# Branch B of a four-branch decoder layer: the exponents of six blocks on GpSimd instead of VectorE

**Profiler page.** The page is one execution under the profiler, slowest core; times in us unless marked ns, Lnnn a source line. Parts: engine busy times, 40 slices in busy tenths (PEclk is TensorE's granted clock), DMA queues, the critical chain, the costliest instruction groups (busy, mean ns, idle before and its releaser), DMA issues.

```text
span 1156.1 us, 23105 instructions
## 1 busy us (share of the span) xinstructions
PE 1072.9 (93%) x9924; PEld 833.6 (72%) x9924; DVE 629.2 (54%) x1033; ACT 327.6 (28%) x527; POOL 361.5 (31%) x347
## 2 busy tenths in 40 slices
PE   1799999989889999999999999999989889999997
PEld 1577786767667777777777787777777767887885
DVE  5773943785463433444443118569999676423544
ACT  4615213311322122122131034144354341001311
POOL 0442543221356222222221233342222138662000
PEclk9999999899999999999999999999999999999999
DMA  9411111110101011011110121111111017412221
GB/s 381 150 37 37 46 55 46 57 35 23 33 25 39 25 34 39 26 32 39 34 35 23 38 64 37 37 56 34 39 34 38 26 31 259 142 37 92 73 91 54
DMA packets 80101, 70.27 MB, mean 61 GB/s; under 512 B 4096, under 2 KB 72960, under 8 KB 78976
## 3 DMA queue, kind: packets, MB, share of 16 engines
q1 hardware_dynamic: 74528, 49.34, 13.7%
q10 hardware_dynamic: 5472, 19.47, 4.6%
HBM read 64.60 MB, written 4.19 MB: 60 GB/s over the span
## 4 chain that ended last, share of the span: by engine, by line
PE 72%; DVE 21%; ACT 3%; DMA 2%; issue 2%; SPq 0%; POOL 0%; DVEq 0%; ACTq 0%
PE bank L553 46%; PE bank L969 8%; PE bank L599 6%; DMA slots<-in_w_mod 1%; DVE slots L1899 1%; DVE slots L1727 1%; DVE slots L1477 1%; DVE slots L1530 1%; DVE slots L1633 1%; PE bank L788 1%; DVE stage L1873 1%; DVE stage L1631 1%; PE bank L784 1%; DMA slots<-in_x 1%; DVE stage L1867 1%
## 5 line engine op out<-in xcount | busy, mean ns | idle before, releaser
L553 PE MATMUL bank<-hn_hi,w_hi 128*128 128x512 f32 x944 | 390.8, 414 | 8.4 <-ACT slots L1038 3.1
L553 PE MATMUL bank<-hn_lo,w_hi 128*128 128x512 f32 x944 | 370.6, 393 | 0.0
L553 PE MATMUL bank<-hn_hi,w_lo 128*128 128x512 f32 x944 | 369.8, 392 | 0.0
L465 POOL CAST w_hi<-w_raw 128x512 fp32r<-128x512 f32 x118 | 82.3, 697 | 650.6 <-PE bank L553 614.8
L553 PEld LDWEIGHTS bank<-hn_hi,w_hi 128*128 128x128 f32 x944 | 178.3, 189 | 54.4 <-issue 7.6
L553 PEld LDWEIGHTS bank<-hn_hi,w_lo 128*128 128x128 f32 x944 | 178.5, 189 | 39.3
L553 PEld LDWEIGHTS bank<-hn_lo,w_hi 128*128 128x128 f32 x944 | 178.9, 189 | 33.8 <-issue 1.7
L467 POOL TENSOR_TENSOR w_lo<-w_raw,w_hi 128x512 fp32r<-128x512 f32 x118 | 161.0, 1364 | 9.4
L1060 ACT ACTIVATE stage<-bank 128x512 f32<-128x512 f32 x64 | 38.3, 598 | 219.3 <-PE bank L553 183.3
L1038 ACT ACTIVATE slots<-bank 128x512 f32<-128x512 f32 x50 | 29.9, 598 | 159.8 <-PE bank L553 159.5
L1631 DVE TENSOR_TENSOR stage<-stage,bank 128x512 f32<-128x512 f32 x48 | 33.0, 687 | 65.4 <-PE bank L599 63.8
(11 more groups left out here) (308 smaller groups left out, 1471.6 us busy)
## 6 DMA issues: line engine op xcount, KB each, us to landing
w_raw<-in_w_in SPq DMA_DIRECT2D x118, 256.0 KB, 2.9
slots<-in_w_mod SPq DMA_DIRECT2D x8, 1024.0 KB, 8.5
slots<-in_x SPq DMA_DIRECT2D x8, 512.0 KB, 7.7
w_branch<-in_w_branch SPq DMA_DIRECT2D x32, 128.0 KB, 2.9
slots<-in_w_mod ACTq DMA_DIRECT2D x8, 512.0 KB, 4.8
slots<-in_w_out ACTq DMA_DIRECT2D x8, 512.0 KB, 5.7
xr<-in_x ACTq DMA_DIRECT2D x8, 512.0 KB, 3.6
out<-xr ACTq DMA_DIRECT2D x8, 512.0 KB, 2.7
```

What stands on the lines that cost most here:

```text
L465: nc.gpsimd.tensor_copy(w_hi[p][:, :, :], w_raw[p][:, :, :]).then_inc(s_w_hi_ready, 1)
L553: last = mm(o, w[p][:, k4, :], h[:, k, n * HALF:(n + 1) * HALF], start=(p == 0 and k4 == 0 and q == 0), stop=(p == 1 and k4 == 3 and q == 2))
```

**Timings so far.**

| what | us |
| --- | --- |
| three runs, median (lowest to highest) | 1161.91 (1161.1 to 1162.35) |
| profiled execution, its own time | 1158.29 |
| its span in the trace | 1156.1 |
| TensorE busy | 1072.9 (93%) |
| VectorE busy | 629.2 (54%) |
| GpSimd busy | 361.5 (31%) |
| ScalarE busy | 327.6 (28%) |
| one 128x128 exponent subtraction on VectorE with GpSimd idle | 0.29 |
| ScalarE's wait for VectorE ahead of its last four score copies (843.62) | 0.84 |

**Task.**

```python
k = (1.0 - lb) * jax.nn.sigmoid(-f_pre)
log_f = jnp.log1p(-k)
def step(S, inp):
    q_c, k_c, v_c, lf_c = inp
    b = jnp.cumsum(lf_c, axis=2)
    rel = jnp.where(causal, b[:, :, :, None, :] - b[:, :, None, :, :], -jnp.inf)
    scores = jnp.sum(q_c[:, :, :, None, :] * k_c[:, :, None, :, :] * jnp.exp(rel), -1)
    o = (jnp.einsum('bhts,bhsv->bhtv', scores, v_c)
         + jnp.einsum('bhtk,bhkv->bhtv', q_c * jnp.exp(b), S))
    b_end = b[:, :, -1:, :]
    S = (jnp.exp(b_end)[:, :, 0, :, None] * S
         + jnp.einsum('bhsk,bhsv->bhkv', k_c * jnp.exp(b_end - b), v_c))
    return S, o
```

**Change tried.** The exponents of blocks 2 to 7 are computed on GpSimd, by the same operations without a wait between them, after the splits of one merge tile each (the tiles counted 18 to 23). GpSimd waits first for the scores of the block that used the buffer last. VectorE keeps blocks 0 and 1.

```diff
@@ GpSimd @@
+            def exponents(i):
+                b, zd = pair(14)[:, :, i * P:(i + 1) * P], dz[i % 2]
+                pool.wait_ge(s_b_scores_done, i - 1)
+                for li, hl in enumerate(LEVELS):
+                    nb = 64 // hl
+                    bb = b.rearrange("p j (n s) -> p j n s", s=2 * hl)
+                    zz = zd[:, li, :, :].rearrange("p j (n s) -> p j n s", s=2 * hl)
+                    mid = bb[:, :, :, hl - 1:hl].to_broadcast([P, 2, nb, hl])
+                    nc.gpsimd.tensor_tensor(zz[:, :, :, 0:hl], mid, bb[:, :, :, 0:hl], ALU.subtract)
+                    nc.gpsimd.tensor_tensor(zz[:, :, :, hl:2 * hl], bb[:, :, :, hl:2 * hl], mid, ALU.subtract)
+                nc.gpsimd.tensor_copy(zd[:, 7, :, :], b)
+                nc.gpsimd.tensor_tensor(zd[:, 8, :, :], b[:, :, P - 1:P].to_broadcast([P, 2, P]), b, ALU.subtract)\
+                    .then_inc(s_b_d_ready, 1)
...
                     merge += 1
+                    if 18 <= merge < 24:
+                        exponents(merge - 16)
@@ VectorE @@
-                if i + 2 < NT:
-                    exponents(i + 2)
                 if i + 1 < NT:
                     merge()
```

**Predicted.** VectorE, busy nearly all of each 20.4 us block, would give way to a loop through GpSimd, ScalarE and TensorE: 16.0 us plus 9.5 of exponents, 25.5, 5 us more, 30 us over six blocks; 1193 us, range 1179 to 1216.

**Outcome.** Slower: a run takes 1.8% more time than it did.

With the exponents of six blocks on GpSimd the kernel takes 1180.91 us (median of four runs, 1178.27 to 1187.75) against 1161.51 us (four runs, 1159.69 to 1162.35): ratio 1.0178, 95% interval 1.0133 to 1.0223. The profiled execution after took 1187.75 us, the longest of its four, so the trace shows more loss than the median: its span is 1185.8 us against 1156.1.

A forecast was written before the change was run, and what follows sets the result against it.

The forecast's parts named there:

- VectorE loses 7 us a block and TensorE alone would need 2 us less: Six blocks of branch B: moving the exponents frees about 7 us of VectorE; TensorE alone would need some 2 us less.
- A period of 16.0 us plus E, the exponents: Loop through one branch B block: splits 3.2 us, exponents, table load, Exp and copies 6.8, TensorE 6.0; period 25.5 us.
- E: GpSimd's time for one block's exponents, on the loop: about 9.5 us; under 4.4 us needed to gain.
- may cost a little: TensorE idles longer per block of branch B, which may cost a little of its clock; no size given.
- The size without collisions: GpSimd's exponents in one block: fourteen 128-element operations of about 0.43 us, one of 256 and a copy, about 7.2 us.
- the 2 to 3 us added for collisions of the two engines: GpSimd's exponents in each block: VectorE and GpSimd hinder each other, 2 to 3 us more.

**Why the prediction was right, and where its terms were off.**

The forecast was 1193 us in a range of 1179 to 1216, for 1161.91 before; measured were 1180.91 against 1161.51. The direction and the mechanism held, and the loss, forecast as 30 us, was 19.4 in the median.

**The main cause.** The exponents went to a place in GpSimd's queue behind a weight split that can't start before TensorE has finished a tile, and ScalarE's queue holds the Exp ahead of the score copies that TensorE needs to finish the next tile. So 6.5 us of exponents, and behind them ScalarE's Exp and copies, lie whole on a loop that sets the block: 24.8 us a block in the trace instead of 20.7. With the exponents put between the splits of the two halves of a weight tile, where GpSimd had been idle, and with one wait more, the kernel took 1146.46 us, a block 18.6; with every exponent made twice at the change's place it took 1218.5, 6.2 us more a block. The same work is a gain of 12.6 us (against 1159.07 in the runs beside it) at one place and a loss of about 20 at the other.

**"VectorE loses 7 us a block and TensorE alone would need 2 us less": right.** VectorE's busy time in a block fell from 18.8 us to 12.0 in the change. With the exponents early, between the two halves, the block fell by 2.1 us and TensorE was busy 110.9 of the 111.6 us of six blocks.

**"A period of 16.0 us plus E, the exponents": the loop was right, one term of it too small.** In a block of the change, from 792.33 to 816.67, the parts are 3.4 (splits), 6.55 (exponents), 6.9 (table load, Exp, copies) and 7.45 (TensorE); forecast were 3.2, E, 6.8 and 6.0. The last is TensorE's clock: 0.77 granted in four blocks (7.5 us), 0.64 in two (8.9 us), where the same stretch kept TensorE busy for 5.82 to 5.96 us at 1.00 in five of the six blocks before. That is 4 x 1.5 + 2 x 2.9, some 12 us over the forecast's 6.0; as one of the six stretches before also ran low, TensorE's busy time rose by 10.7 us, of the 24.6 that the six blocks lost in this trace. The forecast said that the idle time "may cost a little" of the clock and put no figure on it.

**"E, the exponents, about 9.5 us": wrong, it was 6.55.** The size without collisions, forecast as 7.2, was about 1 us too high: a 128-element operation took 0.40 us (0.43 reckoned) and the next one started 0.36 us behind it, and the 256-element subtraction took 0.61 (0.72 reckoned). The step that failed was the 2 to 3 us added for collisions of the two engines; in the change they cost some 0.45 us. The term was read from one VectorE operation that sat behind a long GpSimd one (1.34 us instead of 0.29), but in the change VectorE had little to do while GpSimd worked: one exponent took 0.85 instead of 0.40, beside a VectorE sum of two SBUF operands, and VectorE's sums over the scores left GpSimd's operations at 0.40 to 0.47. Where the two run short operations against each other, in the kernel with the early exponents, GpSimd's mostly took 0.45 and VectorE's 0.37 to 0.40. (The Trainium skill, "SBUF — State Buffer", section "SBUF: two separate sides", says that a VectorE operation with two SBUF inputs and a GpSimd operation take one pair of ports in turn, the later one waiting for the whole of the other. VectorE's 1.32 us beside a 1.28 us split, in the kernel with the early exponents, agree; the short operations there, 0.45 and 0.37 in a common rhythm of 0.41 where alone they take 0.40 and 0.29, don't add up to a full exclusion of each other, and the measurement decides.)

**The two misses partly cancel, and that was luck:** 25.5 us a block forecast, 24.8 in the trace, with E 3 us too large and TensorE's stretch 1.5 to 2.9 us too small. What is left of the 30 us: the block before was taken as 20.4 and was 20.7 over six, and the median run lost 5 us less than the six blocks of the profiled one, whose time was the longest of the four and whose mean clock was the lowest (0.959 against 0.967 to 0.977). Whether the other runs had shorter blocks stays open, as only one was traced; the clock does not order them, for the shortest run had 0.967 and two longer ones 0.977.

**Moving the Exp on ScalarE doesn't help.** With the Exp behind the score copies, GpSimd as in the change, the kernel took 1178.28 us: GpSimd left the path (its exponents were ready 6.6 us ahead of the Exp), and a chain of scores, copies, Exp and VectorE's multiplications set the block at 23.85 us, with a granted clock of 0.86 in each block. So that run doesn't test the place of the exponents; the one with the exponents early does. **Collisions alone are the lesser part:** the kernel before with GpSimd's operations added into spare memory took 1167.21 us against 1159.07, though there VectorE still made its own exponents beside them and set the block.

**What to carry to other kernels.**

Work moved to an engine with spare time takes a place in that engine's queue, and it costs or pays by that place: ask what the operation ahead of it waits for, and what the engine that reads the result has queued behind that read. Add the terms once around the loop, from a wait back to itself; if the moved work lies on it, its whole length counts, however idle the engine is on average. Here GpSimd idled 9.3 to 12.5 us of each block, but ahead of the weight split, while it waited for TensorE, and not behind it, where the exponents were put.

**What the runs showed that was not expected.**

A wait of some 4 us of TensorE in each block cost more than itself: the stretch behind it ran at a granted clock of 0.77 or 0.64, 1.5 to 2.9 us on 6, while the shorter waits of the kernel before, 0.2 to 1.9 us, left it at 1.00 in five of six blocks. And short operations of VectorE and GpSimd hinder each other far less than a short one behind a long one; VectorE in the kernel with the exponents early:

```profile
803.13 1.32 DVE L1863 TENSOR_TENSOR stage<-stage,slots 128x128 f32<-128x128 f32 x1
...
805.31 0.37 DVE L1866 TENSOR_TENSOR stage<-stage,slots 128x128 f32<-128x128 f32 x1
```

Beside a weight split VectorE's 128x128 product took 1.32 us, beside GpSimd's 128x128 subtractions 0.37, alone 0.29.
